# Issue position of the group norm's scaling and the retention state's casts on ScalarE in a two-layer decoder trunk

### What is the reference?

```python
def step(s, qkv):
    qc, kc, vc = qkv
    scores = jnp.einsum('bihd,bjhd->bhij', qc, kc) * intra[None]
    o = jnp.einsum('bhij,bjhe->bihe', scores, vc)
    o = o + jnp.einsum('bihd,bhde->bihe', qc, s) * q_decay[None, :, :, None]
    s = s * chunk_decay[None, :, None, None] + jnp.einsum(
        'bjhd,bjhe->bhde', kc * k_decay[None, :, :, None], vc)
    return s, o
...
mu = jnp.mean(o, axis=-1, keepdims=True)
var = jnp.mean(jnp.square(o - mu), axis=-1, keepdims=True)
o = ((o - mu) * lax.rsqrt(var + GN_EPS)).reshape(b, t, RET_HEADS * RET_DV).astype(h.dtype)
y = (jax.nn.silu(h @ w_g) * o) @ w_o
```

### What does the change do?

The scaling at the end of `gn_gate` is no longer issued there: the function returns it, and the retention layer issues it after the next piece of its own work (`step` and a `yield`), ahead of `tail`. The bf16 casts of the new state move from behind the state's update to behind the chunk's output and statistics, one `yield` later. The sample stream's `gn_gate` issues its scaling at once, as before. No instruction is added or removed.

```diff
--- before.py
+++ after.py
@@ -819,7 +819,7 @@
                 stt(on_ap, ob, st[:, 6:7], g_ap, ALU.subtract, ALU.mult, [obb, gbuf] + B, [onbuf])
                 ts(v, st[:, 7:8], cf[:, epc:epc + 1], 256.0, ALU.add, ALU.mult, B + [cfb], B)
                 rsq(v, y, t, True, B)
-                act(u_ap, on_ap, AF.Copy, [onbuf] + B, [ubuf], scale=y)
+                return lambda: act(u_ap, on_ap, AF.Copy, [onbuf] + B, [ubuf], scale=y)
 
             def layer0(cx, tile_i, P, rider=None, sfin=None, deep=False):
                 NT = TT
@@ -995,8 +995,6 @@
                         else:
                             stt(Sst[:, hd, a, :], Sst[:, hd, a, :], float(cdp[hd]), pbs[a][0][:, :], ALU.mult, ALU.add,
                                 [Sb[hd][a], pbs[a][1]], [Sb[hd][a]])
-                        if c < nch - 1:
-                            act(Sbf[:, (c + 1) % 2, a, :], Sst[:, hd, a, :], AF.Copy, [Sb[hd][a]], [Sbfb[(c + 1) % 2][a]])
                     yield
                     ob, obb, _ = pb(P)
                     mm(ob[:, :], sTm[:, si, :], vv[:, c, :], True, zero, [sTmb[si], vb[c]], [obb])
@@ -1004,7 +1002,10 @@
                         for a in range(2):
                             mm(ob[:, :], qT[p][:, a, cs], Sbf[:, c % 2, a, :], False, a == 1, [qTb[p][a], Sbfb[c % 2][a]], [obb])
                     gs = c % 2
-                    gn_gate(ob[:, :], obb, gg[:, c, :], gb[c], uu[:, gs, :], ub[gs], on[:, gs, :], onb[gs], CF_EP + hd)
+                    later.append(gn_gate(ob[:, :], obb, gg[:, c, :], gb[c], uu[:, gs, :], ub[gs], on[:, gs, :], onb[gs], CF_EP + hd))
+                    if c < nch - 1:
+                        for a in range(2):
+                            act(Sbf[:, (c + 1) % 2, a, :], Sst[:, hd, a, :], AF.Copy, [Sb[hd][a]], [Sbfb[(c + 1) % 2][a]])
 
                 def tail(hd, c):
                     gs = c % 2
@@ -1016,6 +1017,7 @@
                     pc(4 * 64)
                     act(uT[:, hd * 4:(hd + 1) * 4, cs], tbv[:, 0:512].rearrange("p (a b) -> p a b", a=4), AF.Copy, [tbb], [uTb[hd][c]])
 
+                later = []
                 wob_ = {}
                 if sfin is not None:
                     SF = Ctx()
@@ -1107,9 +1109,12 @@
                         yield
                         yield from core(hd, c)
                         yield
-                        for _ in range(2 if deep else 1):
+                        step()
+                        yield
+                        if deep:
                             step()
                             yield
+                        later.pop(0)()
                         if c > 0:
                             tail(hd, c - 1)
                             yield
@@ -1205,7 +1210,7 @@
                     if (n + 1) % (NB * 2) == 0:
                         yield 1
                         PF.free(pi)
-                        gn_gate(bk[:, :], bb, gq[:, 1024:1536], gqb, S0h[(n + 1) % 2][:, :], S0hb[(n + 1) % 2], S0[n % NR][:, :], S0b[n % NR], CF_EPS + h)
+                        gn_gate(bk[:, :], bb, gq[:, 1024:1536], gqb, S0h[(n + 1) % 2][:, :], S0hb[(n + 1) % 2], S0[n % NR][:, :], S0b[n % NR], CF_EPS + h)()
                         yield 0
                         tb, tbb, pi = pb(PF, True)
                         tbv = tb[:, :].bitcast(BF16)
```

### Where does the old version spend its time?

How to read it: one execution, slowest core, us unless ns; L and a number is a source line. 1 busy time by engine, 2 the same in 40 slices (tenths; PEclk the granted TensorE clock), 3 DMA queues, 4 the chain that set the end, 5 groups by cost and what they waited for, 6 DMA issues and landing times.

```text
span 2280.3 us, 38746 instructions; the slowest of 8 cores (2265.4 to 2280.3 us)
## 1 busy us (share of the span) xinstructions
PE 2025.8 (89%) x12058; PEld 973.7 (43%) x12058; DVE 1170.4 (51%) x2770; ACT 758.7 (33%) x1480; POOL 225.4 (10%) x421
## 2 busy tenths in 40 slices
PE   5887998889988898969999878999899998998997
PEld 2433444334333344434444333434455554444554
DVE  3675455544456435446556456455445554555323
ACT  2323232332335224233333324333223442453111
POOL 1001011010122211101122012210000000000000
PEclk9998999999999999979999889999899999999998
DMA  8987797698766879645588676653433234231333
GB/s 193 210 190 146 216 210 200 163 236 192 213 207 197 224 197 187 112 148 177 163 227 226 195 216 206 201 196 126 151 103 100 102 117 114 91 99 64 115 131 107
DMA packets 128390, 380.27 MB, mean 167 GB/s; under 512 B 19744, under 2 KB 23968, under 8 KB 128160
## 3 DMA queue, kind: packets, MB, share of 16 engines
q1 hardware_dynamic: 81712, 240.15, 32.7%
q0 software_dynamic: 46480, 137.65, 28.9%
HBM read 341.43 MB, written 104.60 MB: 196 GB/s over the span
## 4 chain that ended last, share of the span: by engine, by line
PE 63%; DVE 16%; issue 8%; DMA 6%; ACT 5%; SPq 1%; DVEq 1%; POOL 0%; ACTq 0%; POOLq 0%
PE pb L529 61%; ACT arL L541 3%; DVE hT L554 2%; PE pb L535 2%; DVE arL L554 2%; DVE arL L563 2%; DMA arG<-st_in 2%; DVE stat L554 1%; DMA xT<-xTp 1%; DVE stat L816 1%; DVE arL L551 1%; DVE Sst L554 1%; DVE arG L554 1%; DMA wf<-wt 1%; DVE stat L557 1%
## 5 line engine op out<-in xcount | busy, mean ns | idle before, releaser
L529 PE MATMUL pb<-hT,wf 128*128 128x512 bf16 x2816 | 659.8, 384 | 21.6 <-DVE hT L554 4.2
L529 PEld LDWEIGHTS pb<-hT,wf 128*128 128x128 bf16 x2816 | 268.5, 99 | 348.7 <-issue 68.1
L529 PE MATMUL pb<-arF,wf 128*128 128x512 bf16 x1408 | 325.9, 383 | 5.9 <-ACT arL L541 2.3
L529 PE MATMUL pb<-wl,hT 128*128 128x512 bf16 (+1 forms) x1152 | 251.1, 370 | 3.6 <-ACT arG L541 2.6
L541 ACT ACTIVATE arL<-pb 128x512 bf16<-128x512 f32 (+2 forms) x262 | 189.0, 734 | 192.1 <-PE pb L529 157.0
L551 DVE TENSOR_TENSOR xT<-pb,xT 128x512 f32<-128x512 f32 x160 | 109.4, 689 | 213.8 <-PE pb L529 213.6
L554 DVE SCALAR_TENSOR_TENSOR arF<-arF,pb 128x512 f32<-128x512 f32 (+1 forms) x176 | 120.5, 686 | 179.6 <-ACT arF L541 121.9
L529 PEld LDWEIGHTS pb<-arF,wf 128*128 128x128 bf16 x1408 | 134.6, 98 | 162.0 <-issue 17.0
L541 ACT ACTIVATE arF<-pb 128x512 f32<-128x512 f32 (+1 forms) x192 | 114.7, 601 | 265.7 <-PE pb L529 260.1
L529 PE MATMUL pb<-arL,wl 128*128 128x512 bf16 (+1 forms) x832 | 198.6, 393 | 2.1 <-ACT arL L541 2.1
L529 PE MATMUL pb<-hT,wl 128*128 128x512 bf16 x800 | 194.3, 390 | 2.1 <-DVE hT L554 1.1
(11 more groups left out here) (98 smaller groups left out, 1978.5 us busy)
## 6 DMA issues: line engine op xcount, KB each, us to landing
wl<-wbd SPq DMA_DIRECT2D x123, 512.0 KB, 4.9
wf<-wbd SPq DMA_DIRECT2D x110, 512.0 KB, 4.3
arG<-st_in POOLq DMA_DIRECT2D x128, 256.0 KB, 5.4
srs<-arG POOLq DMA_DIRECT2D x128, 256.0 KB, 3.9
wf<-wbd SPq DMA_DIRECT2D x88, 352.0 KB, 3.5
wf<-wt POOLq DMA_DIRECT2D x50, 512.0 KB, 9.1
wl<-wt POOLq DMA_DIRECT2D x41, 512.0 KB, 11.3
wbd<-wl SPq DMA_DIRECT2D x41, 512.0 KB, 13.9
```

The source lines that it names most:

```text
L529: S.op("pe", lambda e: e.matmul(out, lhsT, rhs, start=start, stop=stop), r, w, d)
```

### How fast was the old version?

| | |
|---|---|
| time, median of 3 runs | 2280.7 us (2278.78 to 2284.69) |
| the profiled execution, its time | 2281.31 us |
| its span on the slowest core | 2280.3 us (cores from 2265.4) |
| TensorE matmul (PE) busy | 2025.8 us, 89% |
| VectorE (DVE) busy | 1170.4 us, 51% |
| ScalarE (ACT) busy | 758.7 us, 33% |
| mean granted TensorE clock of the cores | 0.953 to 0.961 of full speed |

### What was predicted before the run?

TensorE was taken to bound the kernel, losing time mainly in short waits on ScalarE. 2280.7 us, less 16.8 us of waits, plus 2 us for the newly chosen stream order, gave about 2266 us, range 2252 to 2285.

### Faster or slower?

Faster: a run takes 0.62% less time than it did.

The changed kernel takes 2271.07 us (median of 6 runs) where the kernel before takes 2281.22 us (median of 6). The ratio is 0.9938 with a 95% interval of 0.9924 to 0.9953, some 14 us less (the two medians by themselves lie 10 us apart); forecast were 2266 us, 2252 to 2285. In some executions the cores of one die show a lower granted clock and take longer, as in one of these six (2540.55 us); the ratios and the times of the experiments leave such executions out, and the table of stages leaves out the cores that show it.

The account below looks back on a forecast made before the run.

Parts of the forecast that it names:

- That TensorE bounds the kernel, and only its waits count: Where the change acts, TensorE is busy 89% of the span; only what it then waits for counts.
- That work which is ready stands behind a waiting scaling: In ScalarE's in-order queue, ready evictions and sample-state casts stand behind waits, 270.6 us idle ahead of the scalings.
- That the scaling finds more of its chain done: Issued one piece later, each of 64 scalings, idle 4.2 us each before, finds more of VectorE's group-norm chain done.
- That the casts belong to the gain: 96 of 120 state casts move later in ScalarE's queue; ready work stands behind their 104.9 us of idle time.
- The sum: TensorE's largest waits on ScalarE's output in two retention stretches, 50.4 us together; an estimated third, 16.8 us, goes.
- That a part returns as waits on VectorE: Part of TensorE's 50.4 us of waits returns as waits on VectorE, which stays as loaded; no separate size.
- The 2 us set against it for the new order: The order of the streams is chosen anew and may fall a little worse: about 2 us more.
- The way to the other side: Evictions going first delay last chunks' scalings before transposes: 16 places, 0.6 us each, 2290 us; slower by over 0.3%: 0.18.

### Why was the prediction right, and where its reasons were not?

The main cause of the measured 0.62% is that work which TensorE waits for, PSUM evictions and casts, stands less often in ScalarE's queue behind a scaling that waits for VectorE: TensorE's waits behind such a scaling came to 26.5 us before the change and to 14.7 us after it, in a kernel whose idle time of TensorE fell by 14.6 us. The later place of the scalings gains in two ways, each worth about half (by the sums of the stages, 19.0 us are gained in all, 9.1 us by the place alone, and 6.8 us with the new order taken out of one stage). The first is the place itself: with the order of all other engines held as before and only ScalarE's positions changed, the kernel ran at 0.996 of the time before, and with the scalings alone moved at 0.9964. The second is the new order in which the build's list scheduler then issues the streams, and of that only the stage of the last retention layer: given the order of before in that stage, the changed kernel ran at 0.9975 (0.9946 to 1.0005) and that stage took 316.9 us in place of 304.4 us. There 5.4 of the 6.3 us behind waiting scalings go, and feed-forward matmuls come to lie between the last chunks' transposes.

- That TensorE bounds the kernel, and only its waits count: right. Its idle time fell by 14.6 us (254.5 to 239.9 us) and its busy time by 2.2 us, in a span that is 16.8 us shorter.
- That work which is ready stands behind a waiting scaling: right, and shown. With new queue positions alone TensorE's waits on evictions into the feed-forward block's and the sample stream's buffers, 6.2 and 2.6 us in the first two retention stages, vanished; all of its waits there fell by 6.2 us, and the kernel gained some 9 us. The sample states' casts, which the prediction names too, are waited for in the last retention stage, 4.0 of the 8.2 us behind a scaling, and the new positions alone did not help there (8.6 us).
- That the scaling finds more of its chain done: right. Its idle time ahead fell from 270.6 to 163.0 us, to 224.9 us when only the positions changed. For the scaling's own output this is worth nothing, as the prediction said: the transposes' wait for it in the first two retention stages stayed at 14.7 and 14.8 us when only the positions changed.
- That the casts belong to the gain: wrong. With only the casts moved, behind the scaling, the kernel was 1.8% slower (1.0177); with only the scalings moved it was as fast as with both. The idle time of 104.9 us ahead of the casts blocked nothing that TensorE waited for in the trace before.
- The sum: six of TensorE's waits on ScalarE's output in two stretches with the retention stages, 50.4 us, of which a third, 16.8 us, was to go. They were not the six largest, as it says: the second stretch has 10.5 us of waits on the squares that a norm sums (`PE pb L529 <- ACT hT L541: 10.5, 10, 7.2`), which this change leaves (13.1 us after). The six came to 35.9 us, 14.5 us less, but the third was a guess, and that the size came out is in part luck: all of TensorE's waits in these stretches fell by only 7.1 us. By the place alone two rows of 8.8 us went, of which 2.6 us were not in the sum; the transposes' waits, 14.7 and 9.0 us, did not shrink by it (14.8 and 10.2 us) and did in the new order (11.8 and 7.4 us).
- That a part returns as waits on VectorE: right. Over the whole execution TensorE's waits on ScalarE fell by 20.7 us and those on VectorE rose by 8.5 us.
- The 2 us set against it for the new order: the step that failed. The new order was not a small loss. It takes 12 to 14 us off the last retention layer's stage (with the new positions 318.3 us in the old order and 304.7 us in the new), where feed-forward matmuls now lie between the last chunks' transposes; and without the new positions it costs time as a whole (1.006, with an interval from 1.0029). The place was overrated and the order misjudged, and the two errors cancelled in the total.
- The way to the other side, a last chunk's scaling delayed by an eviction that goes first: it did not show. The transposes' waits in the first two retention stages are the same within 0.1 us with the new positions.

In the last retention stage the two ways need each other: the new order alone took 6.8 us from it, the new positions alone added 1.8 us, both together took 12.1 us, and the waits on the sample states' casts went (8.2 to 0.6 us) only with both. Why the new order clears these casts with the new positions and not with the old ones was not followed up. Open too is whether the new order costs anything in the other stages: giving the old order to all but that stage came to 1641.6 us by the sum of stages 1 to 6, against 1644.3 us in the changed kernel, within what the runs can tell.

### What carries over to other kernels?

An engine that is busy for a third of the time can still hold up the one that bounds the kernel: look for an instruction whose idle time ahead is long (4.2 us each here) and ask which ready instructions stand behind it, and which of those TensorE waits for; only these are the gain. Moving an instruction later is safe only with what follows it in mind: an instruction that is needed soon, as the state's cast, must stay ahead of the one that waits. Where a scheduler chooses the order in the build, replay the old choices in the new code and the new choices in the old code before a difference is put down to either.

### What did the runs show that was not expected?

- The same casts, one place later in ScalarE's queue, cost 1.8% (1.0177) when they fall behind the scaling and nothing that the runs show when they stay ahead of it (0.996 with, 0.9964 without).
- ScalarE's back-to-back instructions overlap in the trace: the scaling takes 722 ns, but the eviction behind it starts 0.63 us after it (488.65 and 489.28 us). The Trainium skill's page "ScalarE: Activation LUTs", section "What ACT_TABLE_LOAD costs", gives an overlap of about 93 ns, with which the trace agrees (0.72 - 0.63 = 0.09 us).
- An order of pieces that was made for one placement is not neutral for another: the changed kernel's order with the old placement ran slower than before, at 1.006 with an interval from 1.0029, and better than before with the new placement.
